# The last product of each rotated query and key chunk, one chunk later in VectorE's order

## The edit

In VectorE's list `fin` of a chunk moves behind `t1` and `t2` of the next one, the last two normalized chunks move behind `t2(a, 1)`, and the first products get a third buffer, the accumulator ACC of the squares; GpSimd's first square of the next tile waits until the last `fin` has read it. `qk_root` on ScalarE is as it was, and so is TensorE's list.

```diff
-    T1s = [f32(5632 + 512 * j, 512) for j in range(2)]
+    T1s = [f32(5632, 512), f32(6144, 512), ACC[:]]
...
             if c == 0:
+                pool.wait_ge(v_fin, 8 * a)
                 pool.tensor_tensor(ACC[:], x, x, op=ALU.mult).then_inc(g_sq, 1)
...
-            if n >= 2:
-                dve.wait_ge(v_fin, 8 * a + n - 1)
-            dve.scalar_tensor_tensor(T1s[n % 2], PSB[4 + n % 2], vcol(V_KG if n < 4 else V_QG), COS, op0=ALU.mult,
+            if n >= 3:
+                dve.wait_ge(v_fin, 8 * a + n - 2)
+            dve.scalar_tensor_tensor(T1s[n % 3], PSB[4 + n % 2], vcol(V_KG if n < 4 else V_QG), COS, op0=ALU.mult,
...
             t2(a, 0)
             if main:
                 norm(i, 0, (2, 3))
+            t1(a, 2)
             fin(a, 0)
-            t1(a, 2)
-            if main:
-                norm(i, 0, (4, 5, 6, 7))
+            if main:
+                norm(i, 0, (4, 5))
             t2(a, 1)
+            if main:
+                norm(i, 0, (6, 7))
+            t1(a, 3)
             fin(a, 1)
-            t1(a, 3)
             t2(a, 2)
-            fin(a, 2)
             for hd in range(4):
...
                 t1(a, hd + 4)
                 t2(a, hd + 3)
-                fin(a, hd + 3)
-                if hd == 0:
+                fin(a, hd + 2)
+                if hd == 1:
                     key_means(a)
             t2(a, 7)
+            fin(a, 6)
             fin(a, 7)
```

More of the change, by code:

```diff
@@ L464, in rope_add @@
             pool.wait_ge(v_t2, 8 * a + n + 1)
-            pool.tensor_tensor(T1s[n % 2], T1s[n % 2], T2s[n % 2], op=ALU.add).then_inc(g_add, 1)
+            pool.tensor_tensor(T1s[n % 3], T1s[n % 3], T2s[n % 2], op=ALU.add).then_inc(g_add, 1)
         def middle(i):
@@ L1261, in fin @@
         def fin(a, n):
-            T1, R2 = T1s[n % 2], R2s[n % 2]
+            T1, R2 = T1s[n % 3], R2s[n % 2]
             dve.wait_ge(g_add, 8 * a + n + 1)
```

## The program it belongs to

```python
h = _rms_norm(x, norm_mix_g)
proj = h @ w_in                      # 512 pooled channels, then q, k, v of 8 heads x 64
q = _rope(_rms_norm(q, q_norm_g), pos)   # x1*cos - x2*sin, x2*cos + x1*sin
k = _rope(_rms_norm(k, k_norm_g), pos)
x = x + concat(pool(u), moba_attention(q, k, v)) @ w_out
x = x + cross_attention(rms(x), rms(mem))    # 4 heads x 256, 256 memory tokens
x = x + conv_ffn(rms(x))                     # silu(gate) * val
```

## The kernel as it stood

| what | value |
|---|---|
| time, median of 3 runs | 2623.02 us (2619.48 to 2670.64) |
| profiled execution | 2614.35 us, span 2613.3 us |
| PE (TensorE) busy | 2263.4 us, 87% |
| DVE (VectorE) busy | 1490.5 us, 57% |
| ACT (ScalarE) busy | 1446.5 us, 55% |
| POOL (GpSimd) busy | 854.4 us, 33% |
| chain that ended last | PE 55%, DVE 12%, issue 10%, DMA 10%, ACT 7%, POOL 6% |

### One profiled run, no edit

How to read it: one execution, slowest core, us unless ns; L and a number is a source line. 1 busy time by engine, 2 the same in 40 slices (tenths; PEclk the granted TensorE clock), 3 DMA queues, 4 the chain that set the end, 5 groups by cost and what they waited for, 6 DMA issues and landing times.

```text
span 2613.3 us, 39870 instructions; the slowest of 8 cores (2596.6 to 2613.3 us)
## 1 busy us (share of the span) xinstructions
PE 2263.4 (87%) x10815; PEld 1023.0 (39%) x10815; DVE 1490.5 (57%) x2655; ACT 1446.5 (55%) x2498; POOL 854.4 (33%) x1081
## 2 busy tenths in 40 slices
PE   4658887798898989988899989999899998999799
PEld 1423333243343434443344434444344443444233
DVE  4455775357745677356665566455565455562384
ACT  3326553266535666266663677646777367783452
POOL 2343463224522254123432244221442222221042
PEclk9779999899999999999999999999999999999999
DMA  7847799843355233643346433364233642226234
GB/s 145 163 123 177 172 190 203 208 121 119 112 166 170 86 115 103 202 130 99 99 123 193 126 90 115 106 190 125 91 102 104 192 114 87 81 77 188 74 121 137
DMA packets 118628, 348.82 MB, mean 133 GB/s; under 512 B 15728, under 2 KB 21616, under 8 KB 117872
## 3 DMA queue, kind: packets, MB, share of 16 engines
q0 software_dynamic: 70496, 254.87, 35.3%
q1 hardware_dynamic: 47920, 91.39, 12.5%
HBM read 329.99 MB, written 48.76 MB: 145 GB/s over the span
## 4 chain that ended last, share of the span: by engine, by line
PE 55%; DVE 12%; issue 10%; DMA 10%; ACT 7%; POOL 6%; DVEq 0%; SPq 0%; ACTq 0%; POOLq 0%
PE dd L580 20%; PE dd L931 9%; PE dd L893 6%; DMA kept_d<-WR 6%; PE dd L873 6%; PE dd L705 4%; DVE SCR L1408 3%; PE dd L757 2%; POOL SCR L563 2%; DVE SCR L1464 2%; ACT PT L1153 2%; POOL SCR L515 1%; PE dd L660 1%; DVE SCR L1411 1%; DVE HT L1238 1%
## 5 line engine op out<-in xcount | busy, mean ns | idle before, releaser
L580 PE MATMUL dd<-HT,WR 128*128 128x512 bf16 (+1 forms) x3648 | 909.7, 386 | 79.3 <-DVE SCR L1413 66.2
L451 POOL DMA_DIRECT2D WR<-kept_d x448 | 249.5, 557 | 1015.8 <-PE dd L580 403.3
L580 PEld LDWEIGHTS dd<-HT,WR 128*128 128x128 bf16 x3648 | 353.7, 99 | 521.4 <-issue 155.4
L1153 ACT ACTIVATE PT<-dd 128x1024 bf16<-128x1024 f32 (+4 forms) x472 | 384.6, 827 | 190.2 <-PE dd L880 88.1
L1408 DVE SCALAR_TENSOR_TENSOR SCR<-dd,VEC,SCR 128x511 f32<-128x511 f32 x352 | 262.7, 746 | 252.2 <-ACT ZZ L1170 250.6
L563 POOL TENSOR_TENSOR SCR<-SCR 128x512 f32<-128x512 f32 x176 | 224.4, 1275 | 376.8 <-DVE SCR L1413 336.8
L931 PE MATMUL dd<-SCR,WR 128*128 128x512 bf16 x1408 | 327.5, 383 | 18.7 <-DMA WR<-w_dn 14.2
L1169 ACT ACTIVATE SCR<-dd,VEC 128x512 f32<-128x512 f32 x352 | 273.7, 778 | 108.2 <-PE dd L580 103.6
L873 PE MATMUL dd<-QTA,KR 80*128 80x512 bf16 x896 | 272.6, 387 | 44.8 <-ACT SCR L1153 24.2
L1411 DVE SCALAR_TENSOR_TENSOR SCR<-dd,VEC,SCR 128x510 f32<-128x510 f32 x352 | 263.3, 748 | 38.5 <-DVE SCR L1408 2.3
L1153 ACT ACTIVATE SCR<-dd 128x1024 bf16<-128x1024 f32 (+4 forms) x232 | 179.7, 775 | 69.1 <-PE dd L880 34.6
(11 more groups left out here) (134 smaller groups left out, 2810.6 us busy)
## 6 DMA issues: line engine op xcount, KB each, us to landing
WR<-kept_d POOLq DMA_DIRECT2D x252, 512.0 KB, 4.2
WR<-kept_d POOLq DMA_DIRECT2D x112, 352.0 KB, 4.0
XS<-xT SPq DMA_DIRECT2D x112, 256.0 KB, 5.4
WR<-kept_d POOLq DMA_DIRECT2D x84, 256.0 KB, 3.6
kept_d<-WR POOLq DMA_DIRECT2D x36, 512.0 KB, 8.6
XT<-xT SPq DMA_DIRECT2D x64, 256.0 KB, 5.8
yT<-OST SPq DMA_DIRECT2D x64, 256.0 KB, 5.3
WR<-w_up POOLq DMA_DIRECT2D x22, 512.0 KB, 8.9
```

The lines of the kernel that those rows point to most:

```text
L451: pool.dma_start(out=w_slot(n), in_=loads[n][0]).then_inc(ld_w[n % SLOTS], 16)
L580: mm = pe.matmul(PSB[bank][:, 0:cols], wt[:, k, cc * 128:(cc + 1) * 128], src[:, k, 0:cols], start=(k == 0), stop=(k == KC - 1))
L1153: act.activation(PT3[m % 3][:, q0:end], DD[m % 2][:, q0:end], AF.Exp, scale=0.125).then_inc(a_pt, 1)
```

## Expected

TensorE was taken to set the pace in the head loop. Near 6.7 us in each of seven tiles, 47 us, and some 4 us in the first gave about 2673 us; the forecast was 2670 us, range 2634 to 2700.

## Measured

The kernel now needs 3.2% more time.

The changed kernel is slower: the ratio to the kernel before is 1.0319, with a 95% interval of 1.0266 to 1.0373. The two executions that the ratio rests on took 2697.71 and 2702.27 us, those of before 2619.48 and 2623.02 us; the two slower executions of each kernel (of the changed one 2847.25 and 2900.88 us, in which half of the chip ran at a granted clock of 0.81 to 0.85) are left out. The forecast was 2670 us, with a range of 2634 to 2700 us.

What follows compares the result with a forecast made beforehand.

Steps and rivals of the forecast that it cites:

- The main cause: Cross-attention head loop: ScalarE's root waits for the last product two chunks back, now a turn later; TensorE stalls some 1.5 us.
- the length of the last product in the turn: Head loop: two key-product halves at 0.42 us each, 0.85 us together, in a turn of 7.6 us where it took 5.77.
- The rest of the loss in the turns: Head loop: three longer turns per tile were forecast to lose 5.5 to 6 us together.
- the chunks normalized later: Two normalized chunks come about 0.7 to 1 us later in each of seven tiles, and TensorE waits for them.
- The first middle: The first tile, counted apart from the seven others: a loss of some 4 us.
- The clock: A lower granted clock after TensorE's stalls could add more loss; no size was given.
- the gain: Removing VectorE's waits for GpSimd, 127.5 us in all, gains little; with a fifth of them gained, 2598 us.

## Afterwards

### Why the prediction was right in its cause and wrong in its size

**The main cause was forecast, and the runs show it.** Of the loss of 3.2%, about 2.5% is a wait of ScalarE for a buffer of inverse roots. The prediction said that the two buffers of inverse roots would make ScalarE's root of a chunk wait for the last product of the chunk two before (VectorE's multiplication by the root), which the change moved a turn later, and that TensorE would stall at the head's squares. TensorE's wait there is 45.3 us in 21 pieces after the change, three in each of the seven tiles in which chunks and heads share a loop; before, there was none. With a third buffer for the roots and all else of the change kept, the kernel went from 1.0319 to 1.0065 times the time of before. With that wait alone put into the kernel before, and its order and buffers untouched, it took 1.0342 times the time of before. The first of these runs puts most of the loss on the wait of the root; the second shows that the wait is enough by itself, with none of the moved products.

**The step that failed: the length of the last product in the turn.** A turn is the time from one head's product to the next, three to a tile. The prediction took two halves of a key product at 0.42 us each from the old trace, 0.85 us in the sum, and made the turn 7.6 us. In the old loop VectorE idled while GpSimd added, and the product came afterwards; in the new order the second product (by the sine) releases GpSimd's add of one chunk at the moment when VectorE starts the last product of the chunk before. Of the key product's halves, the one beside the add took 1.48 us; a query product took 2.34 us where it took 1.38. Turns became 8.39 us and more. When the add was held back until the product had ended, the halves took 0.42 us again, the turn 7.34 us, and the ratio fell from 1.0319 to 1.0212. So the turn would have been near 7.6 us, and what was left out is this overlap: 30.1 us over the seven tiles (188.6 less 158.5 us from the first to the last head product). The rest of the loss in the turns was forecast a little too high, at 5.5 to 6 us per tile: with the add held back it was 4.4 us (30.5 us in seven tiles). The overlap costs only by way of the root: with three root buffers the half product still took 1.48 us, and the turn was 6.04 us.

The Trainium skill says on the page "SBUF — State Buffer", section "Who interferes with whom", that a VectorE instruction with two SBUF inputs contends with a GpSimd instruction that reads SBUF, and in its section "Summary: rules for kernel authors" that the second one to issue is blocked until the first finishes. The trace agrees: the add ran from 1156.43 to 1157.73 us, the second half of the product, started at 1156.53 with both inputs in SBUF, ended at 1158.01.

**The second mis-sized term: the chunks normalized later.** The prediction gave 0.7 to 1 us per tile to the two normalized chunks that moved behind the second product. It was 2.6 us: from a tile's first head projection to its first head product, the seven tiles took 93.7 us before and 111.7 us after. Rows of VectorE and GpSimd ahead of the loop after the change show most of it:

```profile
1139.40 1.41 DVE L1239 SCALAR_TENSOR_TENSOR HT<-XT,VEC,R_N 128x512 bf16<-128x512 f32 x2
1140.73 0.68 DVE L1260 TENSOR_TENSOR SCR<-dd,SCR 128x512 f32<-128x512 f32 x1
1141.33 2.41 DVE L1239 SCALAR_TENSOR_TENSOR HT<-XT,VEC,R_N 128x512 bf16<-128x512 f32 x2
...
1141.56 1.63 POOL L465 TENSOR_TENSOR SCR<-SCR 128x512 f32<-128x512 f32 x1 [3.24 <-DVE SCR L1260]
```

The second pair of normalized chunks (L1239) takes 2.41 us, the first 1.41: the second product between them had just released an add on GpSimd. TensorE's projection of the first head, which needs these chunks one by one, waits for both the 0.68 us and the 1.0 us. How the rest of the 2.6 us is shared between the exchanged first product and TensorE's clock (granted from the first head projection to the first head product of this tile: 0.79 after the change, 0.87 before) was not separated. With the old order there and all else of the change kept, the stretch was 93.4 us again and the ratio 1.022.

The trace of before already held this price, where that kernel too ran two normalized chunks beside an add:

```profile
1110.38 2.42 DVE L1238 SCALAR_TENSOR_TENSOR HT<-XT,VEC,R_N 128x512 bf16<-128x512 f32 x2
...
1110.61 1.63 POOL L465 TENSOR_TENSOR SCR<-SCR 128x512 f32<-128x512 f32 x1 [0.22 <-DVE SCR L1259]
```

By these two rows the pair of chunks that was to move behind an add would have been priced about 1 us higher (2.42 against 1.41 us; an estimate), and they hint that a product beside an add does not keep its 0.42 us.

**The first middle.** The prediction put some 4 us on it. There TensorE makes the memory's keys in place of the heads' queries, and its waits for the root rose from 2.7 to 10.7 us; but from its first multiplication by the cosine to the start of its last query product it took 51.8 us before and 51.0 us after, so no loss shows.

**The clock.** The prediction said that a lower granted clock after the stalls could add to the loss, without a price. The three turns of one tile, busy us and records by engine, and the granted clock; before, after, and with the add held back:

```profile
1125.70:1143.60 17.90, 17.45 (x85) 8.13 (x83) 11.89 (x23) 14.08 (x25) 6.91 (x9) 1.00 0.71 192
```

```profile
1153.60:1180.80 27.20, 19.57 (x85) 8.47 (x83) 14.25 (x25) 14.57 (x26) 7.35 (x9) 0.94 0.55 138
```

```profile
1148.40:1171.40 23.00, 17.92 (x85) 8.07 (x83) 12.02 (x25) 14.42 (x26) 6.91 (x9) 1.00 0.61 162
```

The columns are the stretch, its length, TensorE's matmuls, its weight loads, VectorE, ScalarE, GpSimd, the granted clock, the DMA share and GB/s. The same 85 matmuls took 2.1 us more where TensorE had idled for 2.47, 1.63 and 2.71 us, and the clock there was 0.94; with the add held back, where no wait was longer than 1.7 us, it stayed at 1.00, the level of 2.4 GHz. Part of the 30.1 us that the held-back add gave back is therefore clock. How much of it over all seven tiles is not known.

**What was right about the gain.** The prediction expected little from removing VectorE's waits for GpSimd, 127.5 us in all, because TensorE's records ran back to back there. With both costs repaired (a third buffer of roots, and the old order ahead of the loop) and these waits still removed in the loop, the ratio was 0.9978 (0.9957 to 0.9999): about 0.2%, 6 us, which the third buffer may have brought as well as the removed waits.

The sum, in shares of the time before: of the 3.2%, the wait of the root made 2.5% (1.0319 to 1.0065; half of its loss in the loop by way of the overlap), the order ahead of the loop 0.9% (1.0065 to 0.9978), and the removed waits, with the third buffer of roots, gave back about 0.2%.

### What to carry to other kernels

When an instruction is moved later in one engine's order, list every buffer it releases, not only the one that was given another copy: here the first products got a third buffer, and the roots, read by the same instruction, kept two and set the pace. An engine's wait may also keep two engines out of each other's way; before removing one, look at what will then run at the same time, and whether both read the same memory. If the trace already holds a row where the two run side by side, take the price from that row. Removing a wait on an engine with slack gains little (here at most about 0.2%) unless the rows of the engine that sets the pace show a gap that it causes.

### What the runs showed of the hardware that was not expected

In the turns read here, the order in time decided which half paid: VectorE's half product grew from 0.42 to 1.48 us when GpSimd's add had started 0.10 us ahead of it, and ended 0.28 us after the add, while the half that had started 0.24 us ahead of the add kept its 0.42 us. Over the whole run the mean of GpSimd's 64 adds rose as well, from 1294 to 1406 ns.

TensorE's clock after a wait is not a constant of the wait's place: in the kernel with the wait alone, 16 matmuls took 3.62 us after an idle time of 2.81 us in one turn and 5.99 us after 3.47 us in the next. The granted clock over the three turns of that tile was 0.85.
